# Expert up weights loaded two steps at a time, as 4 MB transfers into neighbouring ring slots

### What does this kernel compute?

```python
def hierarchical_moe(xn, w_group, b_group, w_expert, b_expert, w_up, w_down):
    ...
    expert_id = g_idx[:, None] * EXPERTS_PER_GROUP + top_idx
    gates = jnp.sum(jax.nn.one_hot(expert_id, N_EXPERTS, dtype=f32) * top_w[..., None], axis=1)
    y = jnp.zeros((B * S, D), f32)
    for e in range(N_EXPERTS):
        h = t @ w_up[e]
        h = jax.nn.silu(h[:, :EXPERT_FF]) * h[:, EXPERT_FF:]
        y = y + gates[:, e:e + 1] * (h @ w_down[e]).astype(f32)
    return y.astype(xn.dtype).reshape(B, S, D)
```

### Which lines change?

An even up step and the next one are loaded by one DMA of 4 MB, where two of the three slots that have gone unused longest are neighbours and the second step is not one of the extras; otherwise a step is loaded alone, as before. The layout in HBM puts the rows of two steps side by side, so that a pair has rows of 32 KB, and a step alone has 16 KB out of each 32 KB. A pair waits until both of its slots have been used (the later of the two), and both steps wait for the whole of it, on the semaphore of the first slot. The fallback path for overfull experts (`dense`) reads the new layout.

```diff
--- before.py
+++ after.py
@@ -109,20 +109,54 @@
                 yield down_step(layer, b, q)
 
 
+def is_up(step):
+
+    layer, n = divmod(step, LAYER_STEPS)
+    first = NB - DEFER[layer]
+    n -= MIX_STEPS
+    return n >= 0 and (n % MOE_STEPS < KT if n < first * MOE_STEPS else n < first * MOE_STEPS + DEFER[layer] * KT)
+
+
+def up_no(step):
+
+    layer, n = divmod(step, LAYER_STEPS)
+    first = NB - DEFER[layer]
+    n -= MIX_STEPS
+    return n % MOE_STEPS if n < first * MOE_STEPS else (n - first * MOE_STEPS) % KT
+
+
 def places_of_steps():
 
-    user, turns, place, before = [None] * SLOTS, [0] * SLOTS, {}, {}
-    for step in load_order():
+    user, turns, place, before, doubles = [None] * SLOTS, [0] * SLOTS, {}, {}, []
+    order = list(load_order())
+    n = 0
+    while n < len(order):
+        step = order[n]
+        n += 1
         if is_extra(step):
             continue
-        n = min(range(SLOTS), key=lambda s: -1 if user[s] is None else user[s])
-        place[step], before[step] = (n, turns[n]), user[n]
-        user[n] = step
-        turns[n] += 1
-    return place, before
-
-
-PLACE, USER = places_of_steps()
+        ages = [-1 if u is None else u for u in user]
+        a = min(range(SLOTS), key=lambda s: ages[s])
+        double = is_up(step) and up_no(step) % 2 == 0 and not is_extra(step + 1)
+        if double:
+            oldest = sorted(range(SLOTS), key=lambda s: ages[s])[:3]
+            pairs = [s for s in oldest if s + 1 in oldest]
+            double = bool(pairs)
+            if double:
+                a = min(pairs, key=lambda s: ages[s] + ages[s + 1])
+        turns[a] += 1
+        steps = (step, step + 1) if double else (step,)
+        last = max([user[a + m] for m in range(len(steps)) if user[a + m] is not None], default=None)
+        for m, s in enumerate(steps):
+            place[s], before[s] = (a + m, a, turns[a] - 1), last
+            user[a + m] = s
+        if double:
+            doubles.append(step)
+            n += 1
+    return place, before, doubles
+
+
+PLACE, USER, DOUBLES = places_of_steps()
 
 
 def late_order(layer):
@@ -524,14 +558,14 @@
 
             if is_extra(step):
                 return extra_loaded[EXTRAS.index(step % LAYER_STEPS)]
-            return slot_loaded[PLACE[step][0]]
+            return slot_loaded[PLACE[step][1]]
 
         def wait_slot(eng, step):
 
             if is_extra(step):
                 eng.wait_ge(loaded(step), 16 * (step // LAYER_STEPS + 1))
             else:
-                eng.wait_ge(loaded(step), 16 * (PLACE[step][1] + 1))
+                eng.wait_ge(loaded(step), 16 * (PLACE[step][2] + 1))
 
         def h_of(t, q):
             return h[:, t, q * QUARTER:(q + 1) * QUARTER]
@@ -597,6 +631,8 @@
             def load(step):
 
                 layer, n = divmod(step, LAYER_STEPS)
+                if step - 1 in DOUBLES:
+                    return
                 if n == EXTRAS[2]:
                     sp.wait_ge(xs_ready, TT * (layer + 1))
                     sp.wait_ge(acc_set, layer + 1)
@@ -616,14 +652,19 @@
                     sp.dma_start(slot(step), mixer_slots[layer, n]).then_inc(loaded(step), 16)
                 else:
                     b, n = SOURCE[step]
-                    sp.dma_start(slot(step), moe_slots[layer, b, n]).then_inc(loaded(step), 16)
+                    if step in DOUBLES:
+                        at = PLACE[step][0]
+                        sp.dma_start(ring[:, at:at + 2, :], moe_slots[layer, b, n // 2]).then_inc(loaded(step), 16)
+                    else:
+                        sp.dma_start(slot(step), moe_slots[layer, b, n // 2, :, n % 2, :]).then_inc(loaded(step), 16)
 
             def dense_expert(layer, b, j):
-                w = moe_slots[layer, bass.ds(b, 1), :, :, j * D:(j + 1) * D].rearrange("b k p n -> p (b k) n")
-                sp.dma_start(ring[:, 0:2, :].rearrange("p a (k n) -> p (a k) n", k=KT // 2),
-                             w[:, 0:KT, :]).then_inc(dense_load[layer], 16)
-                sp.dma_start(ring[:, 2, :].rearrange("p (q n) -> p q n", q=NQ),
-                             w[:, KT:MOE_STEPS, :]).then_inc(dense_load[layer], 16)
+                for a in range(2):
+                    w = moe_slots[layer, bass.ds(b, 1), :, :, a, j * D:(j + 1) * D].rearrange("b k p n -> p (b k) n")
+                    up = ring[:, 0:2, :].rearrange("p r (k a n) -> p a (r k) n", k=2, a=2)
+                    down = ring[:, 2, :].rearrange("p (q a n) -> p a q n", q=2, a=2)
+                    sp.dma_start(up[:, a, :, :], w[:, 0:4, :]).then_inc(dense_load[layer], 16)
+                    sp.dma_start(down[:, a, :, :], w[:, 4:6, :]).then_inc(dense_load[layer], 16)
 
             def dense(layer):
                 sp.wait_ge(flag_ready, layer + 1)
@@ -1104,7 +1145,7 @@
                     up = ring[:, 0:2, :].rearrange("p a (k n) -> p (a k) n", k=KT // 2)
                     down = ring[:, 2, :].rearrange("p (q f n) -> p f q n", q=NQ, f=FT)
                     with pe.Fori(0, NE) as e:
-                        pe.wait_ge(dense_load[layer], e * 32 + 32)
+                        pe.wait_ge(dense_load[layer], e * 64 + 64)
                         for f in range(FT):
                             pe.wait_ge(dense_h[layer], e * FT + (f + 1))
                             for g in range(2):
@@ -2082,7 +2123,8 @@
         "lambda_vectors": np.concatenate([a[f"diff_lambda_{n}"] for n in ("q1", "k1", "q2", "k2")]),
         "gate_weights": gate.reshape(KT, P, 2 * MH).transpose(1, 0, 2),
         "mixer_slots": np.stack([np.stack(m) for m in mixers]),
-        "moe_slots": np.concatenate(moe, axis=2),
+        "moe_slots": np.concatenate(moe, axis=2).reshape(LAYERS, NB, MOE_STEPS // 2, 2, P, SLOT)
+                       .transpose(0, 1, 2, 4, 3, 5),
         "final_norm_g": a["final_norm_g"],
     }
 
```

### Where does the old version spend its time?

One profiled execution on the slowest core, in us unless ns is written; L12 is line 12 of the kernel. 1 busy time (PEld: TensorE's weight loads), 2 busy tenths in 40 slices (PEclk: granted clock), 3 DMA queues, 4 the chain that ended last, 5 costly groups with the idle time before them and its releaser, 6 DMA issues.

```text
span 1167.3 us, 13917 instructions
## 1 busy us (share of the span) xinstructions
PE 878.2 (75%) x6212; PEld 453.5 (39%) x6212; DVE 213.0 (18%) x474; ACT 126.9 (11%) x326; POOL 15.1 (1%) x34
## 2 busy tenths in 40 slices
PE   6999998956765665648999988897566666667565
PEld 5868454413221211225667745443222323222312
DVE  3743231100011100000226343201100000000001
ACT  1312010000000000100113332000000000000002
POOL 1000000000000000000000000000000000000000
PEclk9999998989798888788999999998997988897977
DMA  9962689999999999999998327999999999999995
GB/s 361 428 247 96 248 333 428 427 428 427 426 428 428 428 425 430 427 426 429 428 427 338 135 73 288 372 427 427 428 427 427 428 428 426 428 428 428 425 428 247
DMA packets 32991, 441.63 MB, mean 378 GB/s; under 512 B 5024, under 2 KB 5152, under 8 KB 6176
## 3 DMA queue, kind: packets, MB, share of 16 engines
q1 hardware_dynamic: 32624, 440.13, 89.9%
q10 hardware_dynamic: 304, 0.56, 0.1%
HBM read 439.63 MB, written 1.05 MB: 378 GB/s over the span
## 4 chain that ended last, share of the span: by engine, by line
issue 38%; PE 33%; DMA 25%; DVE 2%; ACT 0%; POOL 0%; SPq 0%; POOLq 0%; DVEq 0%
DMA ring<-in_moe_slots 24%; PE bank L801 7%; PE bank L972 4%; PE bank L943 4%; PE bank L896 3%; PE bank L812 2%; PE bank L1024 2%; PE bank L957 2%; PE bank L753 1%; PE bank L929 1%; PE bank L1186 1%; PE bank L1018 1%; PE bank L1142 1%; DMA ring<-in_mixer_slots 1%; PE bank L1160 0%
## 5 line engine op out<-in xcount | busy, mean ns | idle before, releaser
L972 PE MATMUL bank<-ring,arena 128*32 128x512 f32 x2016 | 299.8, 731 | 167.6 <-DMA ring<-in_moe_slots 155.8
L972 PEld LDWEIGHTS bank<-ring,arena 128*32 128x32 f32 x2016 | 62.9, 122 | 363.2 <-DMA ring<-in_moe_slots 216.0
L943 PE MATMUL bank<-ring,arena 128*32 128x256 f32 x1280 | 82.8, 406 | 26.3 <-DMA ring<-in_moe_slots 20.8
L801 PE MATMUL bank<-hx,ring 128*128 128x256 f32 x384 | 85.0, 380 | 0.0
L1839 DVE TENSOR_TENSOR arena<-bank,cols 128x512 f32<-128x512 f32 x32 | 22.1, 692 | 342.5 <-PE bank L929 342.4
L801 PEld LDWEIGHTS bank<-hx,ring 128*128 128x128 f32 x384 | 72.3, 190 | 10.2 <-issue 0.8
L929 PEld LDWEIGHTS bank<-arena,xs 128*128 128x128 f32 x512 | 61.8, 198 | 32.4 <-issue 32.0
L957 PE MATMUL bank<-arena 128*128 128x256 f32 x256 | 71.0, 408 | 0.0
L929 PE MATMUL bank<-arena,xs 128*128 128x128 f32 x512 | 67.5, 287 | 1.8 <-DVE arena L1852 1.2
L1352 ACT ACTIVATE arena<-bank 128x512 f32<-128x512 f32 x16 | 9.6, 598 | 525.6 <-PE bank L972 525.6
L943 PE MATMUL bank<-ring,hx 128*32 128x256 f32 x640 | 45.9, 437 | 26.5 <-DMA ring<-in_moe_slots 25.1
(11 more groups left out here) (248 smaller groups left out, 566.2 us busy)
## 6 DMA issues: line engine op xcount, KB each, us to landing
ring<-in_moe_slots SPq DMA_DIRECT2D x186, 2048.0 KB, 40.6
ring<-in_mixer_slots SPq DMA_DIRECT2D x15, 2048.0 KB, 22.3
arena<-in_moe_slots SPq DMA_DIRECT2D x4, 2048.0 KB, 10.0
hx<-in_moe_slots SPq DMA_DIRECT2D x2, 2048.0 KB, 7.7
ring<-in_mixer_slots SPq DMA_DIRECT2D x2, 1024.0 KB, 8.6
xs<-in_x_turned SPq DMA_DIRECT2D x2, 512.0 KB, 4.5
hx<-in_x SPq DMA_DIRECT2D x2, 512.0 KB, 8.0
out<-xs SPq DMA_DIRECT2D x2, 512.0 KB, 3.1
```

The costliest lines, as they stand in the source:

```text
L801: ins = pe.matmul(bank_of(name)[:, c * S:(c + 1) * S], w[:, k, n:n + P], xT[:, k, :], start=(k == 0), stop=(k == KT - 1))
L943: ins = pe.matmul(y[e * CAP:(e + 1) * CAP, 0:QUARTER], turned[:, f, e * CAP:(e + 1) * CAP], w[:, e, f, :], start=(f == 0), stop=(f == FT - ...
L972: ins = pe.matmul(hy[half][e * CAP:(e + 1) * CAP, :], xg[buf][:, n, e * CAP:(e + 1) * CAP], slot_e(step)[:, e, half * HALF:(half + 1) * HALF],
```

### How long did it take before?

| | us |
|---|---|
| median of 3 timed runs | 1171.94 |
| lowest, highest | 1171.12, 1172.63 |
| profiled execution, its time | 1169.06 |
| its span in the profile | 1167.3 |
| TensorE matmul busy | 878.2 (75%) |
| VectorE busy | 213.0 (18%) |
| ScalarE busy | 126.9 (11%) |

### What was expected?

The prediction took the kernel to be bound by the DMA where up steps are loaded. It added 5.6 us for two gaps in the stream and 0.5 us at the end to 1171.9 us: 1178.0 us, range 1168.5 to 1181.5 us.

### Faster or slower?

New time over old: 1.0031, so close to no change.

| | before | after |
|---|---|---|
| median of 16 runs, us | 1171.14 | 1175.03 |
| lowest, highest, us | 1169.62, 1172.76 | 1172.05, 1176.71 |
| profiled execution, its time, us | 1169.06 | 1174.53 |
| its span, us | 1167.3 | 1172.8 |

The ratio is 1.0031, with a 95% interval of 1.0024 to 1.0039: slower by 0.31%, or 3.6 us (the two medians lie 3.9 us apart). The two profiled executions lie 5.5 us apart, more than the medians, because that of before, at 1169.06 us, was faster than all 16 runs of the table.

What follows compares the result with a forecast made beforehand.

Steps and rivals of the forecast that it cites:

- What binds: Both long stretches where up steps are loaded: bound by the DMA at 427 GB/s, so lost time isn't given back.
- The first gap: Start of the first layer's experts: the pair also needs up step 1, so its load is issued about 2.8 us later.
- The second gap: Start of the second layer's experts: same work behind the load issued at 736.63 us; both gaps together cost 5.6 us.
- The rate: DMA stream: stays the same, as the engines show no idle time between 16 KB rows and longer rows remove little.
- The strongest case for the other side: 32 KB rows halve a hidden cost per row: 1.0% over some 900 us, 9 us back, end 1169 us; faster 0.18.
- Later pairs: Pairs after those at the layers' starts: six or more steps are in flight ahead of them, so they cost nothing.
- The end: Last up pair: two steps of 3.64 us after its landing instead of one, mostly absorbed by 1.86 us idle; adds 0.5 us.
- The sum: Whole kernel: 1171.9 + 5.6 + 0.5 = 1178.0 us; slower by over 0.2% given 0.70.
- The start of the sum: Time of the kernel before, to which the predicted losses were added: 1171.9 us.

### Why was the prediction right on the whole, and where its terms were off?

The main cause of the outcome is that the DMA stream stands still where each layer's experts start. There every slot of the ring is full, and the first load of the second batch, now a pair, must wait until two neighbouring slots are free instead of one. The timelines show that load 2.94 us later in the first layer and 4.65 us later in the second, 7.6 us in sum, with windows that move 0 GB/s in between. With these two waits alone added to the kernel before, and no pair, it took 1178.2 us against 1170.3 us, a ratio of 1.0075 (1.0058 to 1.0091). The longer rows of the pairs, 32 KB in place of 16 KB, give about 4.4 us back, and 3.6 us of loss are left (ratio 1.0031).

**What binds.** The prediction said that the DMA binds in both long stretches and that time lost in them isn't regained. That held: the two added waits alone cost 7.8 us by the medians (6.8 to 10.7 us by the ratio) where the timelines put 7.6 us, although one lies a thousand microseconds from the end.

**The first gap.** It was put at 2.8 us, from a gather of 1.16 us and one up step of 1.75 us between the old release and the new one. The measured delay was 2.94 us.

**The second gap.** This term was mis-sized. The prediction took the second layer for a copy of the first, another 2.8 us; it was 4.65 us. The rows that it cited for this show when the load was issued there, not which slots it would need. In the first layer of the changed kernel up steps 0 and 1 lie in neighbouring slots, and the pair takes these. In the second they lie in slots 5 and 3, and the only neighbours among the three oldest are slots 5 and 6, whose last user is up step 2. The wait is longer by one more up step of 1.75 us. The two gaps together were forecast at 5.6 us and measured at 7.6 us. Following the ring's slots through the first layer would have shown it.

**The rate.** This step failed. The prediction kept the rate at 427 GB/s, since the DMA engines showed no idle time between rows of 16 KB. But a share of 1.01 only says that the engines always had a packet in work; a cost for each packet can lie inside it. From 240 to 540 us the changed kernel moved 430 GB/s. With the same 45 pairs as 4 MB transfers of 16 KB rows the stretch showed 428 GB/s, and the kernel took 1178.4 us (ratio 1.0069, 1.0054 to 1.0085); with the new layout but single loads it took 1170.7 us (ratio 1.000). So neither the size of the transfer nor the layout brings it, only the length of the rows: 0.38%, 4.4 us (1.8 to 7.1 us by the ends of the intervals). The strongest case for the other side, a rate higher by 1.0% worth 9 us, named the right mechanism and, where it acts, about the right size: the 45 pairs carry 189 of the 440 MB, which take 442 us at 427 GB/s, and 4.4 us is 1.0% of that (0.4 to 1.6% by the intervals). Over the whole stream it is half as much as that case needed.

**Later pairs.** All pairs but the two at the starts were said to cost nothing, having six or more steps in flight ahead of them. The kernel with 45 pairs of short rows and that with the two waits and no pairs took 1178.4 and 1178.2 us, so nothing shows. Nor does TensorE's clock: the mean granted clock of the first was 0.885, of the second 0.902, at the same time.

**The end.** The prediction added 0.5 us because the last up pair would leave two steps to compute behind its landing. This wasn't seen. The last down step waited 1.87 us for its load, against 1.86 us before. The last two up steps were loaded singly, as no neighbouring slots were among the oldest, so TensorE had one step behind the last landing. It took 2.48 us at a granted clock of 0.75, where the same step took 3.64 us at 0.50 before; the prediction counted with 3.64 us. With single loads where each layer's second batch starts, and 50 pairs elsewhere, these two steps were a pair, and there too the last down step waited 1.85 us for its load: the second step behind the landing was absorbed whole.

**The sum.** Forecast were 6.1 us of loss and 1178.0 us; measured were 3.6 us (0.31%) and 1175.0 us, slower as forecast. The second gap too small by 1.85 us and a rate gain of 4.4 us left out pull in opposite directions. That they partly cancel is luck: with the second gap right and the rate still fixed, the forecast would have been about 1180 us. The start of the sum, 1171.9 us from three runs, was 0.8 us above the median of 16 as well. So the direction and its main cause were foreseen, the closeness of the number was not.

**The cross-check.** With the first pair of each layer's second batch split into single loads, and 50 pairs elsewhere, the kernel took 1167.0 us against 1170.3 us, ratio 0.997 (0.996 to 0.998): once the gaps are gone, the long rows make it faster than before, by 3.5 us (2.2 to 4.7). For 50 pairs this is less than the 4.4 us found for 45, and the intervals of the two overlap.

The Trainium skill, in "DMA: Bandwidth & Descriptors", section "Rules for kernel authors", asks for at least 1 MiB per DMA over 128 partitions for the highest bandwidth. The runs agree: transfers of 2 MB and of 4 MB with the same rows moved 427 and 428 GB/s.

### What carries over to other kernels?

Where a stream is bound by the DMA, look at the moments when the ring is full and nothing is in flight: a coarser load is issued when its last slot is free, and the stream stands still until then. Use coarse loads where others are queued ahead of them and fine ones at such a restart. Where a transfer wants neighbouring slots, follow the real slot numbers through the whole program, since the second layer needn't start like the first. Here the kernel with single loads at the two starts and pairs elsewhere was the fastest of all, 1167.0 us.

### What did the runs show of the hardware?

A row costs something beyond its bytes even at 16 KB. The changed kernel merged 45 x 128 = 5760 pairs of rows, 360 on each of the 16 DMA engines, and that gave 4.4 us: about 12 ns for each row saved (5 to 20 ns by the ends of the intervals). The kernel with 50 pairs and single loads at the starts merged 400 pairs of rows on each engine and was 3.5 us faster than that before: about 9 ns for each (6 to 12 ns). The packets agree: 32271 with 45 pairs of short rows, 26512 with long ones, 5759 fewer.

The Trainium skill, in "DMA: Bandwidth & Descriptors", section "Why small descriptors are slow (HBM only)", names a fixed overhead of about 3 cycles for each packet, and 32 bytes of metadata for each operation. A fixed cost for each packet agrees with the runs here, where fewer packets of the same bytes took less time. With the 850 MHz of that page's section "Where 436 GB/s comes from", an estimate of 3 cycles is 3.5 ns, if they are cycles of that clock; this is less than the 9 to 12 ns measured, and what else is in them stays open.

Fewer transfers alone gave nothing: the pairs with short rows leave out 45 x 16 = 720 of the packets under 512 B (5024 became 4304), and their ratio of 1.0069 is within the interval of the kernel with only the waits.
